# Joined changes of three stages: the second gate loop's weight transfers, its pair sums, the start of the down projections and the end of an attention stage

### What does this kernel compute?

```python
def first_block(x, ...):
    ...
    h = rms_norm(x, norm_ffn_pre[l])
    f = (jax.nn.silu(h @ w_ffn_gate[l]) * (h @ w_ffn_up[l])) @ w_ffn_down[l]
    x = x + rms_norm(f, norm_ffn_post[l])
    return x

def conv_ffn(x, w_up, conv_w, conv_b, w_down):
    h = x @ w_up
    h = lax.conv_general_dilated(
        h, conv_w[:, None, :], window_strides=(1,),
        padding=[(CONV_WIDTH - 1, 0)],
        dimension_numbers=('NWC', 'WIO', 'NWC'),
        feature_group_count=h.shape[-1]) + conv_b
    a, g = jnp.split(h, 2, axis=-1)
    return (jax.nn.silu(g) * a) @ w_down

def second_block(x, ...):
    h = x
    for layer in range(DEPTH):
        ...
        att = forgetting_attention(q, k, v, log_f)
        uv = jax.nn.gelu(proj[..., V_END:G_END])
        ...
        sg = chunked_spatial_gating(u, vg, gmlp_norm_g[layer], w_spatial[layer], b_spatial[layer])
        mix = jnp.concatenate([att, sg], axis=-1)
        h = h + mix @ w_out[layer]
        h = h + conv_ffn(rmsnorm(h, norm_ffn_g[layer]), w_up[layer], conv_w[layer],
                         conv_b[layer], w_down[layer])
    return rmsnorm(h, norm_final_g)
```

### What does the change do?

In H each of the four weight transfers of a tile is issued when the low part of the operand that reads its buffer has been formed, and signals a semaphore of its own; ScalarE waits for that one. GpSimd in H no longer waits for weights, and starts the pair sums of a tile after VectorE has written that tile's hidden values. In E and H the down projection's loads of pairs 4 to 12 wait for a high part instead of a low part; the first PSUM bank group is taken two pairs earlier; pair 17 has another operand slot; in H ScalarE forms the high parts of pairs 5 and 6 ahead of the last convolution. In F the six splits that stood between the last attention steps come after them, and two of four loads ahead of them wait for fewer gated stores.

```diff
--- before.py
+++ after.py
@@ -209,13 +209,14 @@
                 ("stream_loaded0", "C", 48 * 2), ("pair_loaded", "EH", 32 * NG), ("pair_summed", "EH", 4 * NG), ("pair_stored", "EH", 16 * NG),
                 ("silu hidden", "EH", 1 + NW), ("y_part", "EH", 28), ("y_added", "EH", 20),
                 ("sums_H sums_L", "EH", 4),
-                ("fast_loaded", "EH", 32 * NW),
+                ("fast_loaded", "E", 32 * NW), ("fast_loaded", "H", 16 * NW),
+                ("stream_loaded1 stream_loaded2", "G", 16 * NW),
                 ("fast_H fast_L fast_P", "EH", 7 * NW), ("fast_sum", "EH", 5 * NW), ("fast_taken", "EH", 2 * NW),
                 ("fast_stored", "EH", 16 * NW + 16)):
             for name in names.split():
                 SHARED.setdefault(name, {}).update({phase: count for phase in phases})
         SHARED["token_sums"] = {"D": 16, "G": 16}
-        SHARED["fast_T"] = {"E": 4 * NW, "H": 32 * NW}
+        SHARED["fast_T"] = {"E": 4 * NW, "H": 16 * NW}
         SHARED["masks_written"] = {"B": 1, "F": 0}
 
         def since(phase, name, value):
@@ -1990,13 +1991,13 @@
         NSLOT = len(OP_SLOTS)
         OP_SLOTS += [[hL[:, 4 * i + j, lo] for j in range(4)] for i in range(2)]
         SLOT_FIRST, SLOT_RING = (0, 1, 2, NSLOT, NSLOT + 1, 7, 3, 4, 5), (0, 1, 2, 7, 6, 3, 4, 5, 8)
-        slot_no = lambda n: SLOT_FIRST[n] if n < NSLOT else SLOT_RING[(n - NSLOT) % NSLOT]
+        slot_no = lambda n: SLOT_FIRST[n] if n < NSLOT else NSLOT if n == 17 else SLOT_RING[(n - NSLOT) % NSLOT]
         slot_before = lambda n: max((m for m in range(n) if slot_no(m) == slot_no(n)), default=None)
         RAW_SLOTS = [halves(rawD[:, 0, :]), halves(rawD[:, 1, :]), [raw_first[:, i, :] for i in range(2)],
                      halves(gsE[:, 0, :]), halves(gsE[:, 1, :])]
         RAW_SLOTS += [[turned_raw[:, 2 * j + i, x] for i in range(2)] for x in (lo, hi) for j in range(4)]
         raw_of = lambda n: RAW_SLOTS[n if n < 9 else 9 + (n - 9) % 4]
-        evac_after = lambda q: NG * q + NG - 1 + 6
+        evac_after = lambda q: NG * q + NG - 1 + (6 if q else 4)
 
         def down_used(e, tag, n):
 
@@ -2015,8 +2016,10 @@
                 e.wait_ge(sem("fast_P"), since(tag, "fast_P", 7 * (NW - 1) + 3))
             elif n >= 9:
                 e.wait_ge(sem("fast_P"), since(tag, "fast_P", 7 * NW))
-            if n >= 4:
+            if n >= 13:
                 e.wait_ge(sem("down_L"), since(tag, "down_L", 2 * (n - 4) + 2))
+            elif n >= 4:
+                e.wait_ge(sem("down_H"), since(tag, "down_H", 2 * (n - 4) + 2))
             if n in (2 * NG - 2, 2 * NG - 1):
                 e.wait_ge(sem("fast_stored"), since(tag, "fast_stored", 16 * (n + 1)))
             if n == 2 * NG:
@@ -2052,7 +2055,7 @@
                 e.wait_ge(sem("hidden"), since(tag, "hidden", FT))
             elif n == 13:
                 e.wait_ge(sem("fast_stored"), since(tag, "fast_stored", 16 * FT))
-            elif n == 17:
+            elif n == 26:
                 e.wait_ge(sem("pair_stored"), since(tag, "pair_stored", 16 * NG))
             for i in range(2):
                 e.activation(OP_SLOTS[slot_no(n)][2 * i], raw_of(n)[i], ACT.Copy).then_inc(sem("down_H"), 1)
@@ -2105,15 +2108,18 @@
             rg, ru = raw[U0 % 2], raw[(U0 + 1) % 2]
             summed = tag == "H"
 
-            def weights(j, it=None):
+            def weights(j, it=None, free=lambda n: None):
+                free(3 if summed else 7)
                 e.dma_start(rg[:, :, :], tile(w_first, c_first, j, it)).then_inc(sem("fast_loaded"), 16)
                 if not summed:
                     e.dma_start(ru[:, :, :], tile(w_second, c_second, j, it)).then_inc(sem("fast_loaded"), 16)
                     return
-                e.dma_start(ru[:, 4:8, :], tile(w_second, c_second, j, it)[:, 4:8, :]).then_inc(sem("fast_loaded"), 16)
-                for i in range(2):
+                for i, s in enumerate(("fast_T", "stream_loaded2")):
+                    free(5 + i)
                     e.dma_start(t_pair(i), tile(up2_sums[i].rearrange("(k p) c -> p k c", p=P), 0, j, it))\
-                        .then_inc(sem("fast_T"), 16)
+                        .then_inc(sem(s), 16)
+                free(7)
+                e.dma_start(ru[:, 4:8, :], tile(w_second, c_second, j, it)[:, 4:8, :]).then_inc(sem("stream_loaded1"), 16)
 
             for i in range(2):
                 e.wait_ge(s_wH, U0 + 1 + i)
@@ -2133,9 +2139,11 @@
                 if it is None:
                     store(None, 0, 0)
                 if following:
-                    e.wait_ge(sem("fast_L"), own("fast_L", tag, 7, it, 7))
-                    e.sem_inc(s_held, 1)
-                    weights(2, it)
+                    def free(n):
+                        e.wait_ge(sem("fast_L"), own("fast_L", tag, n, it, 7))
+                        e.sem_inc(s_held, 1)
+
+                    weights(2, it, free)
                 else:
                     e.wait_ge(sem("fast_stored"), since(tag, "fast_stored", 16 * NW - 16))
                     for n in range(3):
@@ -2199,25 +2207,27 @@
 
             def tile_loaded(j):
                 e.wait_ge(sem("fast_loaded"), since(tag, "fast_loaded", 32 * j))
-                if tag == "H":
-                    e.wait_ge(sem("fast_T"), since(tag, "fast_T", 32 * j))
 
             if tag == "E":
                 tile_loaded(1)
                 weight_sums(0, None)
             for t in range(NW):
-                if t > NG:
+                if t > NG and tag == "E":
                     pair_sums(t - NG - 1)
-                if t < NW - 1:
+                if t < NW - 1 and tag == "E":
                     tile_loaded(t + 2)
                 if t < NG and tag == "E":
                     weight_sums_next(parts, 1)
                 if t > NG:
+                    if tag == "H":
+                        e.wait_ge(sem("hidden"), since(tag, "hidden", t + 1))
+                        pair_sums(t - NG - 1)
                     pair_store(t - NG - 1)
                 if tag == "E" and t < NW - 1:
                     weight_sums(1, t)
                 if t >= NG:
                     pair_load(t - NG)
+            e.wait_ge(sem("hidden"), since(tag, "hidden", FT))
             for p in range(NW - NG, NG):
                 pair_sums(p - 1)
                 pair_store(p - 1)
@@ -2246,8 +2256,10 @@
                 e.activation(dst, src, ACT.Copy).then_inc(sem("sums_H"), 1)
 
             def high(q, c, it):
-                if Q_T[q] and tag == "H":
-                    e.wait_ge(sem("fast_T"), own("fast_T", tag, 32 * c + 32, it, 32))
+                if tag == "H":
+                    s, phase = (("fast_loaded", "H"), ("fast_T", "H"), ("fast_loaded", "H"), ("stream_loaded2", "G"),
+                                ("fast_T", "H"), ("stream_loaded2", "G"), ("stream_loaded1", "G"))[q]
+                    e.wait_ge(sem(s), own(s, phase, 16 * c + 16, it, 16))
                 elif Q_T[q]:
                     e.wait_ge(sem("fast_T"), own("fast_T", tag, 4 * c + Q_T[q], it, 4))
                 else:
@@ -2340,10 +2352,10 @@
                         down_high(e, tag, n)
 
             ffn_tiles(e, turn)
-            if conv:
-                up_start(NW - 1, None)
-                tile_silu(NW - 1, None)
             for n in range(5, ND):
+                if n == 7 and conv:
+                    up_start(NW - 1, None)
+                    tile_silu(NW - 1, None)
                 down_high(e, tag, n)
                 for q in range(2):
                     if n == evac_after(q):
@@ -2773,8 +2785,9 @@
                     unit_ready_F(e, u)
                     (queries_rows, keys_rows, values_rows, gate_rows)[part](p)
             e.wait_ge(sem("o_att_stored"), 16 * (2 * NPAIR - 1))
-            e.wait_ge(sem("F_gated_stored"), 16 * (NPAIR - 1))
             for i, (j, n) in enumerate(((0, 2), (2, 1), (3, 2), (5, 1))):
+                if i > 1:
+                    e.wait_ge(sem("F_gated_stored"), 16 * (NPAIR - 4 + i))
                 e.dma_start(f32(hL[:, j:j + n, :]), o_scr[MIX[j]:MIX[j] + n].rearrange("k p t -> p k t"))\
                     .then_inc(s_o[i], 16)
 
@@ -2954,12 +2967,12 @@
                         vg_squares_of(p)
                     if l == 5:
                         vg_root(p)
-                if ph == PH - 1 and 3 <= l <= 5:
-                    for j in (2 * l - 6, 2 * l - 5):
-                        mix_H(e, j)
                 if ph == PH - 1 and l == 0:
                     fill(0)
+            mix_H(e, 0)
             o_upper(NS - 1)
+            for j in range(1, 6):
+                mix_H(e, j)
             e.wait_ge(sem("o_att_taken"), NPAIR * NB + NS)
             mix_H(e, 6)
             e.wait_ge(sem("F_gate_vector"), 6 * NPAIR)
@@ -3124,17 +3137,16 @@
                         vg_normalised(gate_in[ph])
                     if l == 7:
                         gate_out(gate_in[ph], 0)
-                if ph == PH - 1 and 3 <= l <= 5:
```

(8 more changed lines are left out.)

### Where does the old version spend its time?

The page is one execution under the profiler, slowest core; times in us unless marked ns, Lnnn a source line. Parts: engine busy times, 40 slices in busy tenths (PEclk is TensorE's granted clock), DMA queues, the critical chain, the costliest instruction groups (busy, mean ns, idle before and its releaser), DMA issues.

```text
span 3113.0 us, 41031 instructions
## 1 busy us (share of the span) xinstructions
PE 2927.4 (94%) x14905; PEld 2392.1 (77%) x14905; DVE 1906.4 (61%) x2692; ACT 1315.8 (42%) x2136; POOL 711.6 (23%) x659
## 2 busy tenths in 40 slices
PE   8999999999989998999999998999988899988998
PEld 6777787778778776788777887888767677777787
DVE  3546566565575747666666573555645777777656
ACT  3541451441452435333334453565735444333444
POOL 3211131121131001334673000433510000243200
PEclk8999999999999999999999999999989999999999
DMA  4246356345442562555558664567664333556865
GB/s 136 76 150 138 117 146 165 101 151 122 127 120 71 211 227 81 146 157 147 181 193 303 206 209 125 154 184 186 172 202 143 102 114 113 176 183 214 276 205 194
DMA packets 333205, 499.85 MB, mean 161 GB/s; under 512 B 19170, under 2 KB 214512, under 8 KB 333056
## 3 DMA queue, kind: packets, MB, share of 16 engines
q1 hardware_dynamic: 276064, 298.16, 30.3%
q0 software_dynamic: 51184, 182.90, 21.2%
q10 hardware_dynamic: 5808, 16.79, 1.8%
HBM read 390.77 MB, written 199.29 MB: 190 GB/s over the span
## 4 chain that ended last, share of the span: by engine, by line
PE 65%; DVE 16%; DMA 6%; ACT 6%; issue 4%; POOL 2%; SPq 1%; DVEq 0%; ACTq 0%; POOLq 0%
PE PS L673 20%; PE PS L2529 14%; PE PS L2549 11%; PE PS L379 5%; PE PS L1506 2%; DVE gate_up L2423 2%; PE PS L1472 1%; DVE w_L L2376 1%; PE PS L1400 1%; PE PS L1389 1%; DMA w_raw<-in_w_ffn_up 1%; PE PS L3219 1%; DVE hidden L2406 1%; DVE silu_out L2403 1%; DVE hidden L2403 1%
## 5 line engine op out<-in xcount | busy, mean ns | idle before, releaser
L673 PE MATMUL PS<-hH,w_H 128*128 128x512 f32 x1072 | 453.9, 423 | 22.6 <-DVE w_L L336 12.6
L673 PE MATMUL PS<-hH,w_L 128*128 128x512 f32 x1072 | 426.5, 398 | 0.0
L673 PE MATMUL PS<-hL,w_H 128*128 128x512 f32 x1072 | 424.8, 396 | 0.0
L336 DVE TENSOR_TENSOR w_L<-w_raw,w_H 128x1024 fp32r<-128x1024 f32 x107 | 131.7, 1230 | 214.9 <-ACT w_H L331 214.7
L673 PEld LDWEIGHTS PS<-hH,w_H 128*128 128x128 f32 x1072 | 207.3, 193 | 68.4 <-issue 12.0
L673 PEld LDWEIGHTS PS<-hH,w_L 128*128 128x128 f32 x1072 | 205.2, 191 | 46.7
L2529 PE MATMUL PS<-sums,w_H 128*128 128x512 f32 x672 | 216.4, 404 | 22.2 <-DVE gate_up L2423 22.2
L2529 PE MATMUL PS<-hH,fast_w 128*128 128x512 f32 x672 | 228.3, 401 | 8.7 <-ACT gate_up L2302 6.3
L673 PEld LDWEIGHTS PS<-hL,w_H 128*128 128x128 f32 x1072 | 206.7, 193 | 35.8 <-issue 1.7
L2529 PEld LDWEIGHTS PS<-sums,w_H 128*128 128x128 f32 x672 | 127.6, 192 | 59.6 <-DVE gate_up L2423 23.8
L2825 POOL TENSOR_SCALAR prob<-prob,den_inverse 128x128 f32<-128x128 f32 (+3 forms) x64 | 110.3, 1723 | 231.9 <-DVE den_inverse L3035 231.6
(11 more groups left out here) (477 smaller groups left out, 6721.4 us busy)
## 6 DMA issues: line engine op xcount, KB each, us to landing
up_sums<-in_w_up POOLq DMA_DIRECT2D x24, 1408.0 KB, 10.3
w_raw<-in_w_in SPq DMA_DIRECT2D x62, 512.0 KB, 4.3
u_scratch<-unit_staged SPq DMA_DIRECT2D x50, 512.5 KB, 4.9
hidden_scratch<-hidden SPq DMA_DIRECT2D x44, 512.0 KB, 4.6
pair_sum<-hidden_scratch POOLq DMA_DIRECT2D x44, 512.0 KB, 4.7
pair_sums<-pair_sum POOLq DMA_DIRECT2D x22, 1024.0 KB, 4.6
turned_raw<-pair_sums SPq DMA_DIRECT2D x88, 256.0 KB, 3.1
turned_raw<-down_sums SPq DMA_DIRECT2D x88, 256.0 KB, 4.2
```

Of the source, the lines that this page charges most:

```text
L336: e.tensor_tensor(wL[c % 2][:, :, :], raw[c % 2][:, :, :], f32(wH[c % 2][:, :, :]), ALU.subtract).then_inc(s_wL, 1)
L673: mm = e.matmul(PS[:, f.bank(o, half), :], w[:, k0 + k, :], x[:, k, half * HALF:(half + 1) * HALF], start=(k == 0 and j == 0), stop=(k == ...
```

### How fast was the old version?

| | us |
|---|---|
| median of 3 runs | 3122.56 |
| the runs | 3115.66 to 3128.23 |
| profiled execution's own time | 3114.73 |
| its span | 3113.0 |
| PE busy | 2927.4 (94%) |
| DVE busy | 1906.4 (61%) |
| ACT busy | 1315.8 (42%) |
| POOL busy | 711.6 (23%) |

### Did it help?

Change in run time: -1.6%.

The kernel after takes 3070.41 us (median of 4 runs, 3069.26 to 3074.98), the kernel before 3121.89 (4 runs, 3115.66 to 3128.23): ratio 0.984, 95% interval 0.9825 to 0.9855. It is 51.5 us faster; 42 were forecast, and the time lies in the range 3062 to 3100.

A forecast was written before the change was run, and what follows sets the result against it. The second gate loop was taken as bound by a ring of waits barely longer than TensorE's work. Gains of 22 + 9 + 11 = 42 us from 3122.6 gave 3081 us, between 3062 and 3100.

The forecast's parts named there:

- 22 from the late tiles of the second gate loop: Second gate loop, last nine of nineteen tiles: 204.94 us should return close to 20.0 each; 22 of 24.9 us counted.
- 9 from the starts of the down projections: Start of both down projections: taking the PSUM copy two pairs earlier returns 6 us in the second, 3 in the first.
- 11 from the end of the attention stage: End of attention stage: ScalarE and VectorE stop 17.9 us for splits; moving these behind the loop gains 11 us.
- The main cause: Second gate loop: GpSimd's pair sums slow VectorE's ring steps, a subtraction from 0.68 to 1.78 us; moving them gains 22.
- ring of waits: Second gate loop: PSUM sum, convolution on ScalarE and VectorE, next PSUM sum, matmuls; barely longer than TensorE's own work.
- The rival to the slow side: Second gate loop: five weight subtractions per tile grow 1.1 us each, nine tiles lose 50 us, about 3128; slower: 0.02.
- the earlier weight transfers count nothing: Second gate loop: earlier weight transfers only shorten ScalarE waits that are off the ring, so 0 us counted.
- run under the output projection's matmuls, except the first: End of attention stage: moved splits, except the first, overlap the output projection's matmuls; 11 of 17.9 us counted.
- The step named the earlier PSUM copy alone: Second down projection's start: TensorE idles 6.6 us, mostly for the PSUM copy behind two late operand pairs; earlier copy returns 6.

### Why was the prediction right, and which of its steps were not?

The forecast was 3081 us, as 22 from the late tiles of the second gate loop, 9 from the starts of the down projections and 11 from the end of the attention stage. The kernel took 3070.41 against 3121.89 us. That the sum came so near is in part luck: in the two traces these parts gained 28.7, 12.3 and 2.1 us (the last as 11.1 less 9.0 lost in the stage behind), so two terms were too small by 6.7 and 3.3 and the third too large by 8.9.

**The main cause held.** In the late tiles of the second gate loop, GpSimd's sums of two hidden tiles ran beside VectorE's steps on the loop's ring of waits (PSUM sum, convolution, next PSUM sum, matmuls) and lengthened them; the change moves them behind the tile's hidden product, where VectorE has slack. With these sums cut to 8 of 512 columns in the kernel before, and nothing else changed, the loop fell from 451.7 to 424.6 us, and the whole change brought it to 423.0. With the sums alone put back, the kernel after took 3097.6 us, 27.2 more. VectorE's groups in the nine late tiles, first before, then after (columns: busy us, mean ns, idle before), show it:

```profile
L2406 DVE SCALAR_TENSOR_TENSOR hidden<-gate_up,conv_columns,hidden 128x1022 f32<-128x1022 f32 x9 | 17.0, 1893 | 0.3
L2403 DVE SCALAR_TENSOR_TENSOR hidden<-gate_up,conv_columns,hidden 128x1023 f32<-128x1023 f32 x9 | 16.3, 1809 | 4.0 <-ACT hidden L2279 3.9
L2406 DVE SCALAR_TENSOR_TENSOR silu_out<-gate_up,conv_columns,silu_out 128x1022 f32<-128x1022 f32 x9 | 14.3, 1588 | 0.3
...
L2376 DVE TENSOR_TENSOR fast_w<-w_raw,fast_w 128x512 fp32r<-128x512 f32 x18 | 12.3, 684 | 0.2 <-ACT fast_w L2257 0.2
...
L2434 DVE COPY conv_columns<-cols 128x8 f32 (+1 forms) x9 | 5.8, 642 | 1.3 <-DVE hidden L2406 1.3
```

```profile
L2388 DVE TENSOR_TENSOR fast_w<-w_raw,fast_w 128x512 fp32r<-128x512 f32 x18 | 21.1, 1172 | 0.0
...
L2418 DVE SCALAR_TENSOR_TENSOR silu_out<-gate_up,conv_columns,silu_out 128x1022 f32<-128x1022 f32 x9 | 11.6, 1283 | 0.3
L2418 DVE SCALAR_TENSOR_TENSOR hidden<-gate_up,conv_columns,hidden 128x1022 f32<-128x1022 f32 x9 | 11.6, 1283 | 0.3
...
L2446 DVE COPY conv_columns<-cols 128x8 f32 (+1 forms) x9 | 1.5, 172 | 1.3 <-DVE hidden L2418 1.3
```

Three of the convolution's four taps took 1.59 to 1.89 us on average before and 1.28 after, and the small copy behind them fell from 0.64 to 0.17. The weight subtractions of `fast_w` from `w_raw` grew from 0.68 to 1.17 us. In the nine tiles taps and copy gave back 17.1 us, while all weight subtractions together took 7.8 more, 57.6 instead of 49.8. So part of the cost went to steps with slack, and the larger part vanished. The nine tiles became shorter by 25.1 us: TensorE idled for 18.8 us less, and its own work took 6.3 us less, at a granted clock of 1.00 instead of 0.97.

The Trainium skill, "SBUF — State Buffer", section "Who interferes with whom", says that a VectorE instruction with two SBUF inputs contends with a GpSimd instruction that reads SBUF; the means of the taps and subtractions above, which have two such inputs, agree.

**The rival to the slow side did not come.** It had five weight subtractions of each tile grow by 1.1 us and delay the ring in full, to 3128 us. All seven subtractions of a tile together grew by 0.9 us on average, not by 5.5, for some had been slowed before and no longer were (those of `w_L` from `w_raw` fell from 1.02 to 0.68 us). The nine late tiles took 179.8 us, 19.98 each: the slack was enough for that.

**That the earlier weight transfers count nothing failed.** With the old transfers, moving the sums alone brought the loop only to 432.7 us, a gain of 19.0; late tiles took 20.9 us. ScalarE waited 24.3 us in eight tiles for weight sums, VectorE 10.0 us for ScalarE's copies, and its subtractions then ran beside the pair sums, just ahead of the next PSUM sum. With the old transfers and the sums cut short the loop took 424.6 us, so the late weights cost little without pair sums beside them. The separate transfers are worth 5.0 us with the sums in the old place and 9.7 with them moved. Taken together the loop gained 28.7 us: 25.1 in the nine late tiles, where 22 were counted, and 3.6 ahead of and behind them, where none were.

**The end of the attention stage was mis-sized.** The stage itself became shorter by 11.1 us, as forecast, but the output projection behind it took 9.0 us longer. The step that failed is that the splits "run under the output projection's matmuls, except the first": only the matmuls of its first product ran beside them. The next needs its own weights' low part, which VectorE formed behind six subtractions of about 1.2 us, so TensorE idled for 5.26 us and resumed below full clock. With the splits put back the kernel took 3074.3 us, 3.9 more. Over eight traces the two stages together took 564.5 to 568.4 us with the splits between the attention's steps and 560.0 to 562.4 with them behind: about 5 us, where 11 were counted.

**The down projections gained more than counted,** 12.3 us in the traces against 9: 6.9 in the second block, where 6 were counted, and 5.4 in the first, where 3 were. The step named the earlier PSUM copy alone. With the copy put back the kernel took 3079.3 us, with only the earlier loads undone 3075.5, and in the second block either undoing lost the whole gain. In the first block the late copy lost 2.3 us and the late loads 0.2, so most of the gain there is not traced to one of the edits.

**What stays open.** The edited parts gained 43.1 us in the two traces (28.7 + 12.3 + 11.1 - 9.0). The whole spans differ by 45.5 and the medians by 51.5, as the profiled execution of the kernel before was 7.2 us under its median and that of the kernel after 1.2. Parts with the same order of work moved too: the stages ahead of the first gate loop took 1224.9 to 1230.6 us over the eight traces, 1225.7 and 1230.6 in two kernels that differ from the kernel before in the second gate loop alone. So what lies beyond the 43.1 is not shown to come from the change.

### What carries over to other kernels?

When two engines slow each other, find which steps of the slowed engine lie on the ring that sets the loop's time, and move the other engine's work beside steps that have slack; then check that late inputs do not push those steps back under it. When splits or copies are moved behind a stage's last step, look at what the next stage asks of the same in-order queue: its own first operands may now stand last. A copy taken earlier may help only if what precedes it on its engine has also been loaded earlier, as in the second block here.

### What did the runs show of the hardware?

In one late tile before, a pair sum and a tap of the convolution overlapped (start, us, engine, line, instruction):

```profile
2726.96 1.35 POOL L2179 TENSOR_TENSOR pair_sum<-pair_sum 128x512 f32<-128x512 f32 x1 [4.20 <-DMA pair_sum<-hidden_scratch]
```

```profile
2727.20 2.20 DVE L2406 SCALAR_TENSOR_TENSOR silu_out<-gate_up,conv_columns,silu_out 128x1022 f32<-128x1022 f32 x1
```

The pair sum ran to 2728.31 us. The tap ended at 2729.40, that is 1.09 us after the pair sum; alone it takes 1.28. The next pair sum began at 2728.40 and ended at 2730.56, 1.16 us after the tap, where 1.27 is the shortest in the late tiles. In this tile the two engines took turns, nearly whole instruction by whole instruction. The Trainium skill, "SBUF — State Buffer", section "Who interferes with whom", calls the port pair that VectorE shares with GpSimd an exclusive lock; these overlaps come within 0.2 us of full turns. VectorE's sums with one input in PSUM, 128x512, kept a mean of 0.688 us before and 0.681 after, with pair sums beside some of them in both.

After the 5.26 us in which TensorE waited, the granted clock was 0.75 over the next 8.00 us, a mix of its two levels, 1.2 and 2.4 GHz. Matmul pairs took 1.22 and 1.05 us there, and 0.62 later. By these figures the lower clock cost about 2 us more, a quarter of the 8.00 by estimate, so the idle time of the moved wait was followed here by a second, smaller loss.
